# Compressed-block projection of a two-layer sparse-attention block: the 16-column operand changes sides on TensorE

## The diff under test

The two operands of each first-layer product change places: the 128x128 weight tile is held in the array, the 128x16 block tile is moved. The result is 128x16, with the hidden units on partitions, so gelu writes `hidc` directly and the two transposes, the copy and a semaphore go. The number of products stays at 96 matmuls in each layer.

```diff
-        hidr = ff[:, 0, 0:2 * P].rearrange("p (v n) -> p v n", v=2)
...
-        cmpT_ready = sem("cmpT_ready")
...
                         for j in range(8):
-                            last = product(ps[0:16, 7, which * P:(which + 1) * P],
+                            last = product(ps[:, 7, which * 16:which * 16 + 16], [v[:, j, :] for v in w],
                                            [v[:, which, 8 * h + j, :] for v in (blk_hi, blk_lo)],
-                                           [v[:, j, :] for v in w], h == 0 and j == 0, h == 1 and j == 7)
+                                           h == 0 and j == 0, h == 1 and j == 7)
                         last.then_inc(half_done, 1)
-                pe.wait_ge(cmpact_ready, 2 * l + 1)
-                for which in range(2):
-                    last = pe.transpose(ps[:, 7, which * 16:which * 16 + NCMP], hidr[0:NCMP, which, :],
-                                        ident[0:NCMP, 0:NCMP])
-                last.then_inc(cmpT_ready, 1)
-                pe.wait_ge(cmpact_ready, 2 * l + 2)
+                pe.wait_ge(cmpact_ready, l + 1)
                 pe.matmul(ps[:, 7, 32:32 + NCMP], col("cmpw2", 192 * l, P), hidc[:, 0, 0:NCMP], start=True, stop=True)
...
-                act.activation(hidr[0:NCMP].rearrange("p v n -> p (v n)"), ps[0:NCMP, 7, 0:2 * P],
+                act.activation(hidc[:, :, 0:NCMP], ps[:, 7, 0:32].rearrange("p (v n) -> p v n", v=2)[:, :, 0:NCMP],
                                ACT.Gelu_apprx_tanh).then_inc(cmpact_ready, 1)
-                act.wait_ge(cmpT_ready, l + 1)
-                act.activation(hidc[:, :, 0:NCMP], ps[:, 7, 0:32].rearrange("p (v n) -> p v n", v=2)[:, :, 0:NCMP],
-                               ACT.Copy).then_inc(cmpact_ready, 1)
```

## The computation

```python
def compress(t, pos_emb, w1, w2):            # t: (1, 256, 64)
    ch = t.reshape(B, S // 16, 16, d)
    blk = jnp.concatenate([ch[:, i:i + n_cmp] for i in range(ratio)], axis=2) + pos_emb
    return jax.nn.gelu(blk.reshape(B, n_cmp, 32 * d) @ w1) @ w2   # (15 x 2048) @ (2048 x 128) @ (128 x 64)

k_cmp = compress(kc, pos_k, ck_w1, ck_w2)
v_cmp = compress(vc, pos_v, cv_w1, cv_w2)
...
s_c = jnp.einsum('bhqd,bcd->bhqc', qi, k_cmp) * scale
```

## Where the time went without the edit

| what | value |
|---|---|
| median of 3 runs (lowest to highest) | 2204.96 us (2200.79 to 2207.05) |
| profiled execution: own time, span | 2207.05 us, 2205.3 us |
| busy share PE, weight load, DVE, ACT | 90%, 77%, 74%, 53% |
| granted TensorE clock, mean | 0.936 |
| granted clock, first 64 us from 1536 us (attention, first of the two layers) | 0.61 |
| granted clock, 64 us from 1926 us (attention, second) | 0.88 |
| first start of L598 and last start of L643 (scores, values), first layer | 1524.74, 1588.4 us |
| the same, second layer | 1914.31, 1966.6 us |

### Profiler output for the unedited kernel

The page is one execution under the profiler, slowest core; times in us unless marked ns, Lnnn a source line. Parts: engine busy times, 40 slices in busy tenths (PEclk is TensorE's granted clock), DMA queues, the critical chain, the costliest instruction groups (busy, mean ns, idle before and its releaser), DMA issues.

```text
span 2205.3 us, 27320 instructions
## 1 busy us (share of the span) xinstructions
PE 1987.9 (90%) x10894; PEld 1705.6 (77%) x10894; DVE 1627.8 (74%) x1989; ACT 1171.0 (53%) x1544; POOL 16.5 (1%) x22
## 2 busy tenths in 40 slices
PE   6869998977999999999999998588979998888997
PEld 6859997766777787877777776487869988777996
DVE  4657887455988889888888887557468994756555
ACT  4434343332877777777777776345434444643442
POOL 0000000000000000000000000000000000000000
PEclk9989999887999999999999999787689998889998
DMA  7426886332988888988988887333039882303551
GB/s 277 152 77 250 337 332 224 127 106 91 358 334 331 341 319 334 338 329 325 341 330 341 331 340 306 115 108 122 1 118 347 347 333 96 134 20 134 191 190 49
DMA packets 71243, 511.46 MB, mean 232 GB/s; under 512 B 8131, under 2 KB 8515, under 8 KB 9667
## 3 DMA queue, kind: packets, MB, share of 16 engines
q1 hardware_dynamic: 69520, 504.40, 60.9%
q10 hardware_dynamic: 1588, 5.24, 0.7%
HBM read 508.56 MB, written 1.05 MB: 231 GB/s over the span
## 4 chain that ended last, share of the span: by engine, by line
PE 70%; DVE 14%; issue 10%; ACT 4%; DMA 1%; POOL 0%; DVEq 0%; SPq 0%; POOLq 0%; ACTq 0%
PE ps L484 20%; PE ps L486 20%; PE ps L485 20%; DVE w_lo L1090 5%; ACT w_hi L1744 2%; PE ps L643 2%; PE ps L788 1%; PE ps L832 1%; PE ps L598 1%; PE ps L612 1%; PE ps L806 1%; DVE resid L1178 1%; DVE xT L1146 1%; DVE rows L1124 1%; DMA ring<-in_stream 1%
## 5 line engine op out<-in xcount | busy, mean ns | idle before, releaser
L1090 DVE TENSOR_TENSOR w_lo<-ring,w_hi 128x1024 fp32r<-128x1024 f32 x862 | 1044.3, 1224 | 444.2 <-ACT w_hi L1744 415.6
L1744 ACT ACTIVATE w_hi<-ring 128x1024 fp32r<-128x1024 f32 x862 | 911.2, 1061 | 770.1 <-PE ps L486 756.8
L484 PE MATMUL ps<-w_hi,x_hi 128*128 128x512 f32 x1008 | 410.9, 408 | 22.6 <-DVE w_lo L1090 11.0
L486 PE MATMUL ps<-w_hi,x_lo 128*128 128x512 f32 x1008 | 397.5, 394 | 0.0
L485 PE MATMUL ps<-w_lo,x_hi 128*128 128x512 f32 x1008 | 396.9, 394 | 0.0
L484 PE MATMUL ps<-x_hi,w_hi 128*128 128x256 f32 x1248 | 360.0, 288 | 13.8 <-DVE x_lo L1139 12.1
L485 PE MATMUL ps<-x_lo,w_hi 128*128 128x256 f32 x1248 | 358.4, 287 | 0.0
L486 PE MATMUL ps<-x_hi,w_lo 128*128 128x256 f32 x1248 | 358.1, 287 | 0.0
L484 PE MATMUL ps<-w_hi,h_hi 128*128 128x512 f32 (+1 forms) x776 | 296.2, 385 | 9.7 <-DVE h_lo L1534 8.8
L485 PE MATMUL ps<-w_lo,h_hi 128*128 128x512 f32 (+1 forms) x776 | 289.7, 377 | 0.0
L486 PE MATMUL ps<-w_hi,h_lo 128*128 128x512 f32 (+1 forms) x776 | 289.1, 376 | 0.0
(11 more groups left out here) (249 smaller groups left out, 1452.0 us busy)
## 6 DMA issues: line engine op xcount, KB each, us to landing
ring<-in_stream SPq DMA_DIRECT2D x479, 1024.0 KB, 4.9
con<-in_consts ACTq DMA_DIRECT2D x1, 2048.0 KB, 21.4
resid<-in_x SPq DMA_DIRECT2D x1, 1024.0 KB, 6.1
arena<-in_ln_rows ACTq DMA_DIRECT2D x2, 512.0 KB, 4.5
out<-rows SPq DMA_DIRECT2D x1, 1024.0 KB, 4.0
arena<-in_w_s ACTq DMA_DIRECT2D x1, 512.0 KB, 5.7
arena<-in_fin_row ACTq DMA_DIRECT2D x1, 512.0 KB, 3.3
ff<-in_fin_row ACTq DMA_DIRECT2D x1, 512.0 KB, 3.6
```

The lines of the kernel that those rows point to most:

```text
L484: pe.matmul(out_, lhs[0], rhs[0], start=start, stop=False)
L486: return pe.matmul(out_, lhs[1], rhs[0], start=False, stop=stop)
L1090: dve.tensor_tensor(lo, ring[:, q % RING, a:a + HALF], hi.bitcast(F32), ALU.subtract)\
L1744: act.activation(half_buffer(m)[0], ring[:, q % RING, a:a + HALF], ACT.Copy).then_inc(hi_ready, 1)
```

## Timing with the edit

The edit cost 0.74% of the run time.

The changed kernel takes 2220.01 us in the median of 8 runs (2208.02 to 2229.27), the kernel before 2205.51 us (2197.31 to 2207.05) beside it; the ratio is 1.0074, 95% interval 1.0049 to 1.0098: 11 to 22 us slower. The profiled execution spans 2216.6 us against 2205.3.

The account below looks back on a forecast made before the run. Attention was taken to wait for a short chain of TensorE, ScalarE and VectorE. Groups delaying it 4.2 us, less 0.9 removed, gave 3.3 and 3.2 us, 6.5 in both layers: 2211 us, range 2202 to 2221.

Parts of the forecast that it names:

- slower: Sign of the whole kernel's time change: slower than before, given chance 0.43; the forecast time was 2211 us.
- no difference: Sign of the whole kernel's time change: same as before, given chance 0.49, against 0.08 for faster.
- the sum: Compression groups up to attention: 4.2 us of delay less 0.9 us removed, 3.3 us a layer, 6.5 us in both.
- the weight load sets the pace: Compression products: loading 128 weight columns makes them start 0.116 us apart, a group of 48 taking 5.6 us, not 3.0.
- what the removal is worth: Tail behind the groups: transposes and copy save 0.73 us, gelu about 0.15; alone this would buy almost nothing.
- the clock inside the groups: Both compression groups: 0.116 us taken for every new product, 2.6 us more a group, without a clock fall.
- a fall of the clock in the groups: Case where the clock falls already in the compression groups: time rises to about 2220 us; no separate chance given.
- the strongest way to the other side: Attention: an earlier clock return after the denser second group saves up to 11 us in the first layer, near 2200 us.

## Looking back

### Why the prediction was wrong

The forecast was 2211 us, about 6.5 us more than before, with "slower" and "no difference" held nearly equal. The measured time is 2220.01 against 2205.51 us, 14.5 more. The direction was right and so was the cost of the weight loads. The size was off by more than two, because the sum took TensorE's clock in the groups as full.

**The main cause.** The two stretches from the first compression product to the first attention score grew from 14.4 and 13.9 us to 21.9 and 21.3 us, 14.8 us in all, against 14.5 between the medians. Two things make it up. First, every product now loads 128 weight columns in place of 16, and starts come 0.112 us apart in place of 0.060. Second, with only 16 columns moved per load, the granted clock fell from 1.00 to 0.50 late in the first group or at its end, and again in the second group. At 0.50 the products came 0.213 us apart, and the untouched rotary products took 3.76 us in place of 1.99 in the first layer. With the same loads but 128 columns moved, the clock stayed at 1.00 from the first to the last product, the two stretches took 17.2 us each, and the kernel ran in 2200.05 us. So of the 14.8 us, 6.2 belong to the loads (17.24 + 17.25 less 14.36 and 13.94) and 8.6 to the clock.

This splits the two stretches, not the whole time. The same code elsewhere, attention above all, moves by several us from one execution to the next. In a second trace of the change the stretches grew by 16.4 us while attention was 12.1 us shorter than in the first.

**Right: the weight load sets the pace.** I read the pace off another line of the kernel before, 32 matmuls with full weights and one moved column, 0.116 us apart on average. The new products came 0.112 us apart at full clock. Loading 128 columns in the old arrangement, with 128 columns moved, gave the same 5.31 us from the first product to the rotary products as the new side with 128 columns did, and 18.09 us for the stretch. The loads alone cost 6.2 us in both layers, where the whole sum came to 6.5. The Trainium skill, "TensorE: Matmul & The Clock Gate", section "LDWEIGHTS (loading the stationary operand)", puts the load at its columns divided by 1.2, in nanoseconds, independent of the contraction rows: an estimate of 107 ns for 128 columns. The traces here agree within 5%, with 112 ns at full clock; no run here varies the contraction rows.

**Right: what the removal is worth.** I took 0.9 us off the tail for transposes, copy and a shorter gelu. From the last product of the second group to the first score it was 5.33 us before (1519.41 to 1524.74) and 4.61 after, 0.7 us less, and 0.8 less (4.52) with 128 moved columns. I also said that this alone would buy almost nothing, because VectorE had only 0.23 us of idle time before its first score step in the first layer and none in the second. No run shows the removal alone. A kernel with only the high by high term, its groups short enough to be off the path, was released by VectorE and ran in 2204.37 us, ratio to before 0.9994 (0.9965 to 1.0024), which agrees, though its rotary products ran at half clock and blur the figure.

**Wrong: the clock inside the groups.** The sum let all of it run at full clock. Per part, first layer: first product to rotary products 3.97 to 6.06 us (2.1 more, 1.6 forecast), rotary products to second group 2.07 to 4.05 us (2.0 more, none forecast), first to last product of the second group 2.99 to 7.13 us (4.1 more, 2.6 forecast), and the tail 0.7 less: 7.5 us, where 3.3 were forecast. I had named a fall of the clock in the groups as a way to about 2220 us, but in half a sentence and without reading a price for it.

Both the price and the warning stood in the trace of the kernel before, at the very 32 matmuls that I used for the pace. Stretches, then the products behind them:

```profile
1825.60:1828.90 3.30, 3.30 (x32) 3.30 (x31) 3.23 (x6) 1.26 (x2) 0.00 (x0) 0.99 0.00 0
1828.90:1829.50 0.60, 0.60 (x4) 0.52 (x3) 0.60 (x2) 0.41 (x1) 0.00 (x0) 0.50 0.00 0
```

```profile
1831.18 0.55 PE L484 MATMUL ps<-x_hi,w_hi 128*128 128x256 f32 x1 [1.67 <-issue]
1831.53 0.41 PE L485 MATMUL ps<-x_lo,w_hi 128*128 128x256 f32 x1
1831.74 0.41 PE L486 MATMUL ps<-x_hi,w_lo 128*128 128x256 f32 x1
```

The clock fell to 0.50 while these full loads with one moved column still ran, ahead of the idle gap of 1.67 us and not because of it. Most of them start 0.112 us apart, the last 0.215, so the average that I took mixes the two clocks. The 128x256 products behind the gap start 0.21 us apart, against 0.11 for the same shape at full clock just ahead of the compression.

**Wrong: the strongest way to the other side.** I put it at 2200 us, by a clock that comes back sooner in attention. The clock that I read for attention, 0.61 and 0.88, was that of two stretches of 64 us that begin up to 12 us late and run past its end; from first score to last value it is 0.55 and 0.77. A second trace of the changed kernel did have more clock in the first layer (0.69 and 0.78) and attention 12.5 us shorter than the kernel before (54.4 and 49.3 us against 63.8 and 52.4). That execution took 2208.27 us, still not below 2205.51, with the groups 16.4 us longer. Attention can thus give back most of what the groups cost, but in no execution of the change did it turn the sign against the median of the kernel before: its fastest took 2207.88 us.

**Open.** The kernel with full loads and 128 moved columns on the new side ran in 2200.05 us, 0.9978 (0.9958 to 0.9998) of the kernel before, although its groups are 6.2 us longer. In its two traces attention took 103.3 and 107.3 us in both layers together, against 116.2 and 116.2. Its executions also had more clock: 0.941 in the median of 12, against 0.937 in 35 of the kernel before. At the same mean clock (0.941 and 0.942) it took 4 us more, 2199.6 against 2195.6. So its lower median goes with the granted clock. Why the clock differs, and whether it does so as a rule, was not isolated: the two traces of the changed kernel alone gave 115.8 and 103.7 us of attention.

### What to carry to other kernels

When an operand of 16 columns meets one of 128, hold the narrow one in the array and move the wide one: here that costs 0.060 us a product, the other way round 0.112 at full clock and 0.213 at half. Price a swap of sides by the load that it adds, read from a run of full loads with few moved columns in the same trace. Then read the granted clock in that run and behind it, since the matmuls that follow pay for it too: here the rotary products took 3.76 us in place of 1.99. What a removed step is worth is bounded by the slack of the engine that the next stage waits for as well: 0.23 us here, against 0.7 us removed.

### What the runs showed of the hardware

TensorE can be busy without a pause and lose its clock. In the changed kernel it is 100% busy from 1504.3 to 1521.7 us (17.40 of 17.40), with products 0.112 us apart that load 128 columns and move 16, and the granted clock fell from 1.00 to 0.50 after 4.4 us of it. With 128 columns moved at the same 0.112 us it stayed at 1.00 for 12.98 us. At 0.50 the pace of the full loads falls with the clock, from 0.112 to 0.213 us.

Filling the time under the load with columns nobody reads made the kernel 19 us faster (2200.05 against 2218.71 us). In the profiled executions nearest to these medians (2199.26 and 2218.32 us), 8.6 us of the difference lie in the groups and 12.5 in attention, with 2 us the other way elsewhere. A second trace of the change had an attention as short as that of the kernel with 128 moved columns (103.7 and 103.3 us). So the part in the groups is shown, and the part in attention may not come with the columns as a rule.
